# One 2 MB transfer for both up-halves of an expert, with the token rows stored in another feature order

### What does this kernel compute?

```python
def grouped_expert_mlp(xf, eid, top_w, w_up, w_down):   # xf (640, 1024), w_up (32, 1024, 512), w_down (32, 256, 1024)
    ...
    x_buf = x_pad[buf_tok].reshape(n_blocks, EXPERT_BLOCK, D)   # token rows sorted by expert
    ...
    def run(args):
        xb, e = args
        a, b = jnp.split(xb @ w_up[e], 2, axis=-1)
        return (jax.nn.silu(a) * b) @ w_down[e]

    out_buf = lax.map(run, (x_buf, blk_exp)).reshape(P, D)
    ...
    y = out_buf[dest].reshape(N, TOP_K, D) * top_w[..., None].astype(xf.dtype)
    return jnp.sum(y, axis=1)
```

### What does the change do?

Both halves of w_up go as one transfer of 2 MB into two neighbouring slots, with one semaphore. A partition then holds eight consecutive rows of w_up, 16 KB, in place of two times four rows, 8 KB each. TensorE waits once, ahead of step 0. To match, ScalarE writes the token rows in another order: row h of a token holds features 8u + 4h + b at place 4u + b, where before it held features 512h to 512h + 511. At the first load of a place, SyncE also waits for what was in the second of the two slots.

```diff
+        def slot_pair(s):
+
+            if s < SLOTS:
+                return ring[:, s:s + 2, :].rearrange("p s n -> p (s n)")
+            return arena[:, A_SLOT + (s - SLOTS) * SLOT:A_SLOT + (s - SLOTS + 2) * SLOT]
+
...
-            filled[s] += 32 if key[0] == "od_in" else 16
+            if key[0].startswith("expert") and key[1] % PER_EXPERT == 1:
+                filled[s] += 0
+            else:
+                filled[s] += 32 if key[0] == "od_in" else 16
...
+                if key[0].startswith("expert") and key[1] % PER_EXPERT == 0 and before_it[n + 1] is not None \
+                        and not before_it[n + 1][0].startswith("expert"):
+                    sp.wait_ge(*released(before_it[n + 1]))
...
-                if j < 2:
-                    src = f["moe_w_up"][l, bass.ds(e, 1), 512 * j:512 * j + 512, :] \
-                        .rearrange("e (p k) n -> p (e k n)", p=P)
-                    sp.dma_start(slot(s), src).then_inc(ring_full[s], 16)
+                if j == 0:
+                    src = f["moe_w_up"][l, bass.ds(e, 1), :, :].rearrange("e (p k) n -> p (e k n)", p=P)
+                    sp.dma_start(slot_pair(s), src).then_inc(ring_full[s], 16)
...
-                    for j in range(PER_EXPERT):
+                    for j in (0, 2):
                         load(n0 + PER_EXPERT * e + j)
...
-                    for j in range(2):
-                        load_part(l, e + NPLACE, j, PLACES[p][j])
+                    load_part(l, e + NPLACE, 0, PLACES[p][0])
...
-                        if k % 4 == 0:
-                            pe.wait_ge(ring_full[s[k // 4]], laps(PER_EXPERT * p + k // 4))
+                        if k == 0:
+                            pe.wait_ge(ring_full[s[0]], laps(PER_EXPERT * p))
...
-                    act.activation(htok[:, t, 512 * half:512 * half + 512], PS[:, (1, 2, 3, 7)[i % 4], :], ACT.Copy) \
+                    act.activation(htok[:, t, :].rearrange("p (h u b) -> p h u b", h=2, b=4)[:, :, 64 * half:64 * half + 64, :],
+                                   PS[:, (1, 2, 3, 7)[i % 4], :].rearrange("p (u h b) -> p h u b", h=2, b=4), ACT.Copy) \
```

### What does the profiler show before the change?

How to read it: one execution, slowest core, us unless ns; L and a number is a source line. 1 busy time by engine, 2 the same in 40 slices (tenths; PEclk the granted TensorE clock), 3 DMA queues, 4 the chain that set the end, 5 groups by cost and what they waited for, 6 DMA issues and landing times.

```text
span 1441.1 us, 21223 instructions
## 1 busy us (share of the span) xinstructions
PE 1260.7 (87%) x7025; PEld 807.8 (56%) x7026; DVE 548.4 (38%) x1316; ACT 376.5 (26%) x762; POOL 392.4 (27%) x743
## 2 busy tenths in 40 slices
PE   6999998978789859999775889998898689999976
PEld 4666775554457445554442856665675445555436
DVE  2111433675612352222111438998313522222213
ACT  2210145554500311111110245664401311111110
POOL 0200100300000013444334129996000133444430
PEclk9999999879989869999998889999699689999998
DMA  9767645310043148999993931100161379999965
GB/s 383 264 227 275 247 176 228 132 59 1 1 175 120 56 173 314 422 424 422 424 424 125 322 117 59 59 30 1 45 248 59 132 286 396 372 417 422 422 275 223
DMA packets 99943, 322.65 MB, mean 224 GB/s; under 512 B 16181, under 2 KB 49947, under 8 KB 77347
## 3 DMA queue, kind: packets, MB, share of 16 engines
q1 hardware_dynamic: 79280, 288.25, 50.3%
q0 software_dynamic: 12464, 21.91, 4.2%
q10 hardware_dynamic: 8131, 11.57, 2.2%
HBM read 312.41 MB, written 27.08 MB: 236 GB/s over the span
## 4 chain that ended last, share of the span: by engine, by line
PE 65%; DMA 9%; SPq 9%; issue 6%; DVE 6%; POOL 3%; ACT 2%; ACTq 0%; POOLq 0%; DVEq 0%
PE PS L632 10%; PE PS L996 9%; PE PS L1123 9%; PE PS L678 8%; PE PS L1018 5%; SPq L520 5%; DMA ring<-in_moe_w_up 4%; PE PS L1064 3%; SPq L523 3%; PE PS L603 2%; DMA ring<-in_ada_w 2%; PE PS L863 2%; PE PS L981 2%; DVE scratch L1589 2%; DMA arena<-in_moe_w_up 2%
## 5 line engine op out<-in xcount | busy, mean ns | idle before, releaser
L1589 DVE TENSOR_TENSOR arena<-arena,PS 128x128 f32<-128x128 f32 (+3 forms) x109 | 40.2, 386 | 294.7 <-ACT arena L1485 187.7
L632 PE MATMUL PS<-arena,ring 128*128 128x320 f32 x512 | 143.4, 444 | 5.7 <-DVE arena L1879 3.7
L996 PE MATMUL PS<-arena 128*64 128x256 f32 x1152 | 134.0, 383 | 13.0 <-DMA arena<-in_moe_w_up 11.9
L1123 PE MATMUL PS<-arena,ring 128*128 128x320 f32 x512 | 141.8, 438 | 3.5 <-issue 2.2
L678 PE MATMUL PS<-ring,arena 128*128 128x256 f32 (+1 forms) x640 | 142.0, 376 | 1.7 <-ACT arena L1298 1.7
L996 PE MATMUL PS<-ring,arena 128*64 128x256 f32 x1056 | 127.5, 393 | 17.2 <-DMA ring<-in_moe_w_up 15.5
L2365 POOL TENSOR_TENSOR arena<-arena 128x655 f32<-128x655 f32 x91 | 129.8, 1426 | 44.8 <-ACT arena L1556 32.0
L678 PEld LDWEIGHTS PS<-ring,arena 128*128 128x128 f32 x640 | 115.8, 192 | 28.5 <-issue 14.5
L632 PEld LDWEIGHTS PS<-arena,ring 128*128 128x128 f32 x512 | 100.0, 196 | 48.6 <-issue 9.7
L1123 PEld LDWEIGHTS PS<-arena,ring 128*128 128x128 f32 x512 | 97.8, 192 | 47.3 <-issue 8.6
L2134 DVE SCALAR_TENSOR_TENSOR PS<-arena,vecT,PS 128x655 f32<-128x655 f32 x125 | 113.0, 904 | 4.2
(11 more groups left out here) (328 smaller groups left out, 1633.4 us busy)
## 6 DMA issues: line engine op xcount, KB each, us to landing
ring<-in_moe_w_up SPq DMA_DIRECT2D x64, 1024.0 KB
arena<-in_moe_w_up SPq DMA_DIRECT2D x64, 1024.0 KB
ring<-in_ada_w SPq DMA_DIRECT2D x48, 1024.0 KB
ring<-in_moe_w_down SPq DMA_DIRECT2D x32, 1024.0 KB
arena<-in_moe_w_down SPq DMA_DIRECT2D x32, 1024.0 KB
arena<-y_rows ACTq DMA_DIRECT2D x10, 1024.0 KB
ring<-in_od_w_in SPq DMA_DIRECT2D x16, 512.0 KB
ring<-in_ev_w_in SPq DMA_DIRECT2D x7, 1024.0 KB
```

The source lines that it names most:

```text
L632: last = pe.matmul(PS[:, b + n, 0:SEG], w[:, k, c:c + P], src[:, tile(k), n * SEG:(n + 1) * SEG], start=(k == 0), stop=(k == KD - 1))
L996: last = pe.matmul(PS[i * BLK:(i + 1) * BLK, 0, 0:2 * P].rearrange("p (a n) -> p a n", a=2), xblk[:, k, :], w[:, k % 4, :, i * P:(i + 1) * P],
L1123: last = pe.matmul(PS[:, 2 * a + n, 0:SEG], w[:, k, a, :], hT[:, k, n * SEG:(n + 1) * SEG], start=(k == 0), stop=(k == KD - 1))
L1589: return dve.tensor_tensor(out, a, b, op)
```

### How fast was the old version?

| | |
|---|---|
| measured time, median of 3 (lowest, highest) | 1439.07 us (1438.09, 1443.93) |
| profiled execution, its own time | 1442.97 us |
| its span in the profile | 1441.1 us |
| busy: TensorE matmul / weight load | 1260.7 / 807.8 us |
| busy: VectorE / ScalarE / GpSimd | 548.4 / 376.5 / 392.4 us |
| HBM read / written | 312.41 / 27.08 MB |
| transfers of w_up / w_down, 1024 KB each | 128 / 64 |
| matmuls of the up-product (line 996), first 1152 and then 1056 by the slots they read | 134.0 + 127.5 us busy |

### What happened to the run time?

New time over old: 1.0028, so close to no change.

The changed kernel took 1447.11 us (median of 20 runs, 1440.14 to 1450.72); the kernel before, beside it, 1442.33 us (median of 20 runs, 1438.09 to 1444.93). The ratio is 1.0028, with a 95% interval of 1.0014 to 1.0041: slower by 2 to 6 us, inside the range that was given and inside half a per cent, but on the side that was not forecast. (A ratio is formed from all runs of both kernels, so it differs a little from that of the medians, here 1.0033.) The kernel before took 3 us more here than the 1439 us, a median of 3 runs, from which the forecast started. The profiled execution took 1448.44 us.

A forecast was written before the change was run, and what follows sets the result against it. The 16 DMA engines were taken as the limit in the two expert stages once preloaded experts are used up. 1439 - 3.8 (cheaper packets) + 3.8 (later matmul start) gave about 1438 us, range 1427 to 1448.

The forecast's parts named there:

- The loss: At each layer's last waiting expert, all 32 matmuls follow the landing instead of 16: about 1.9 us per layer, together +3.8 us.
- The saving by longer packets: Weight queue, expert stages: half the w_up packets at 9 ns fixed each saves 1.9 us per layer, 3.8 us both.
- The pace between: Expert stages before the last waiting expert: DMA engines set the pace, so the joined wait adds nothing there.
- The strongest way to slower: Gathers and scatters behind 16 KB packets: 2.4 us more per gather, 1455 us if a third showed; slower by over 0.5%: 0.15.

### Why was the prediction near, and on the wrong side?

The prediction was 1438 us, as the sum of a saving and a loss of 3.8 us each that cancel, with 0.65 on a change within half a per cent. The change stayed within half a per cent, but the kernel is slower by 4.8 us (medians of 1442.33 and 1447.11 us, ratio 1.0028, interval 1.0014 to 1.0041). The loss came about as forecast; the saving that was to cancel it did not.

**The main cause is the overlap lost at the last expert of each layer.** With two halves, TensorE ran the first 16 matmuls of an up-product under the second half's transfer, and 1.95 us followed the last landing; with one transfer of 2 MB all 32 follow, 3.67 us. When the changed kernel was given two transfers for the last expert alone, it took 1443.31 us in place of 1447.11. In the kernel before, with no change but the waits, the ratio was 1.0041 with all waits joined and 1.0090 (interval 1.0060 to 1.0120) with the wait joined at the last expert alone; with the waits joined at all experts but the last it was 1.0012 (0.9993 to 1.0030), which can't be told from no change.

**The saving by longer packets is the step that failed.** The step took 9 ns per packet as saved and said that 1.9 us per layer, 3.8 us in all, would come of it if all of it lay on the path. The weight queue spent 38.50 us of an engine on a MB with 8 KB runs and 38.29 us with 16 KB runs, 1.0 us per layer and not 1.9. The extra fixed time per packet had been read from a line through two queues of different kinds, one of gathers and scatters. In the profiled executions, from the first load of a free place to the last landing, the changed kernel took 1.4 us less in layer 0 and 0.4 us less in layer 1, 1.8 us in all, and it lost 2.2 us ahead of these loads. Nor did a saving reach the measured time: with two transfers at the last expert, which takes the lost overlap away and keeps the longer packets for all others, the changed kernel took 1443.31 us and the kernel before 1441.49 (ratio 1.0009, interval 0.9996 to 1.0022). What took the saving away was not separated.

**The loss was placed rightly, and its size was about right.** The step said that 1.9 us per layer would be added, and only at the last expert that waits. The changed kernel's profile has 1.72 us per layer, 3.4 us in all, and 2.7 us (by the ratios) to 3.8 us (by the medians) came back with two transfers at the last expert. What the step left out is that TensorE waits for longer in one piece, and that an up-product behind such a wait can run at the clock's lower level. In the kernel before with joined waits the last product of layer 1 took 5.36 us behind a wait of 1.93 us with all waits joined; with the last one joined, the last products of both layers took 5.34 and 5.36 us behind waits of 3.43 and 3.06 us. In the changed kernel's one profile both last products ran at the upper level, 3.67 us, so this isn't shown for it.

**The pace between is the transfers', as said.** In the changed kernel an up-product at the lower clock took 5.36 us behind a wait of 2.46 us, and the next one started with no wait at all. From TensorE's timeline of the changed kernel:

```profile
702.30 5.36 PE L1006 MATMUL PS<-arena 128*64 128x256 f32 x32 [2.46 <-DMA arena<-in_moe_w_up]
707.60 0.75 PE L991 MATMUL PS<-cst,arena 128*128 128x128 f32 x4
708.27 1.94 PE L1028 MATMUL PS<-ring,arena 128*64 128x512 f32 x8
710.14 0.33 PE L1016 MATMUL PS<-cst,arena 128*128 128x128 f32 x1
710.52 3.67 PE L1006 MATMUL PS<-ring,arena 128*64 128x256 f32 x32
```

The slow matmuls ate up the next wait. The Trainium skill (TensorE: Matmul & The Clock Gate, HAM oscillation — how this bites in real kernels) tells of a kernel whose matmuls wait for a DMA in every tile and then start at the lower clock each time, and counts that as lost time. The trace agrees in part that the clock falls behind such waits: 5.36 us behind 2.46 us here, but 3.67 us behind 2.06 us at the last expert of layer 1. It differs on the price: with the waits joined at all experts but the last, the clock was 0.95 ahead of layer 0's last expert, and the time could not be told from that of the kernel before.

**The strongest way to slower was a real effect off the path.** It said that each gather would take 2.4 us longer behind 16 KB packets. From issue to landing a gather took 8.1 us in place of the 6.6 us of the kernel with the new row order alone, a scatter 8.8 in place of 6.8, but TensorE waited for none of them in the stretch where the transfers set the pace. At the start of layer 1 one may have counted, as said below. No cost of the new row order can be told from none: alone it gave a ratio of 1.0005 (0.9994 to 1.0017).

**What stays open.** In the profiled execution of the changed kernel, 2.9 us lie in the combine step of layer 0, and 2.1 us in the first 15 us of layer 1's expert stage, where the first gather landed 0.7 us later and the first up-product took 6.38 us in place of 5.06. Of the three kernels with 2 MB transfers two showed that slow start in layer 1, of the five with 1 MB none; that hints at the gather behind longer packets, and no run took it alone. But in layer 0 the first up-product took 6.5 to 6.6 us in five of the eight kernels, three of them with 1 MB, so a long one doesn't need the longer packets. The combine step took 38.0 to 38.5 us in all other profiles, so its 2.9 us aren't shown to belong to the change. How much of the 4.8 us is the lost overlap and how much the clock was not separated either. Nor is it known why the kernel before with the last wait alone joined took 12.5 us more by its median, where the two expert stages of its profile show 6.3 us.

### What carries over to other kernels?

Where transfers set the pace, what mattered here was the end of the stretch: count what the consumer still has to do once the last bytes have landed, and keep that last piece small. Merge transfers for the experts in the middle if the packets pay, and keep the last one in pieces. A fixed cost per packet is to be read from the same queue at two sizes; a line through queues of different kinds gave 1.9 us per layer where 1.0 was there.

### What was not expected of the hardware?

Joining one wait out of 32 per layer cost more (ratio 1.0090, interval 1.0060 to 1.0120) than joining all 32 (1.0041, 1.0022 to 1.0060). The engine that comes early to the last wait idles there for longer, 3.06 to 3.43 us in place of 1.66 and 1.93, and in both layers then ran at the lower clock. The length of a wait alone doesn't tell the level behind it: in layer 0, behind a wait of 3.00 us the up-product took 3.67 us with all waits joined and 5.36 us with all but the last joined, in profiles of otherwise equal kernels; and 5.36 us followed a wait of only 1.77 us:

```profile
677.70 3.67 PE L997 MATMUL PS<-arena 128*64 128x256 f32 x32 [3.00 <-DMA arena<-in_moe_w_up]
```

```profile
676.54 5.36 PE L997 MATMUL PS<-arena 128*64 128x256 f32 x32 [3.00 <-DMA arena<-in_moe_w_up]
...
710.44 5.36 PE L997 MATMUL PS<-ring,arena 128*64 128x256 f32 x32 [1.77 <-DMA ring<-in_moe_w_up]
```

Within one kernel the time of a run goes with its mean granted clock: the 20 runs of the changed kernel go from 1440.14 us at 0.934 to 1450.57 us at 0.924, so a single run doesn't show a change of 0.3%. Between kernels the clock says much less. With the wait joined at all experts but the last, the median granted clock was 0.929, the kernel before beside it had 0.933, and the times were 1442.29 and 1440.70 us, a difference that can't be told from none: a lower clock where the transfers set the pace costs nothing that was measured.
